# Normalising the convolved rows of the middle passes in channel layout

## The edit

It acts in passes 1 to 14; pass 0 and the last keep the old way. The transposes to token layout move to after the sixth of the eight ga groups and feed only the statistics. GpSimd works out each token's root and its product with the mean, SyncE writes these 4 KB to DRAM and reads them back to all 128 partitions (512 KB in SBUF) ahead of the a_out load, and VectorE multiplies by the root and subtracts the product in the channel layout, in eight instructions. ScalarE then applies gain, bias and SiLU. ScalarE's four normalising activations and the sixteen transposes back are gone. VectorE's order changes too: the last taps come before the end of fo1 instead of between the final norms, and the statistics ahead of three of those norms; GpSimd takes the root ahead of the output stores.

```diff
+    MID = range(1, n_prompt - 1)
...
+    crd = nc.dram_tensor("crd", [n_prompt, 2, TP], F32, kind="Internal").ap()
...
+        cs = sb("cs", [128, 2, 4], F32)
+        csb = sb("csb", [128, 2, TP], F32)
...
-            order += [("ga", m, i) for i in range(8 if more else 6) for m in M]
+            order += [("ga", m, i) for i in range(8 if t == 0 else 6) for m in M]
+            if t > 0:
+                order += yt_keys(t) + [("ga", t, i) for i in (6, 7)]
             if t == 0:
                 order += [("gb", S, i) for i in range(4)]
                 order += [("rowsum", 0, 0)]
@@ -349,17 +361,13 @@
                 order += [("gb", 0, i) for i in range(5, 8)]
                 order += [("gb", S, i) for i in range(4, 8)]
             elif more:
-                order += [("gb", m, i) for i in range(4) for m in M]
-                order += yt_keys(t)
-                order += [("gb", m, i) for m in M for i in range(4, 8)]
+                order += [("gb", t, i) for i in range(8)]
...
+            if key[0] == "yt" and key[1] in MID:
+                return s_sty, tcnt(key[1], 2 * key[2] + 1)
+            if key[0] == "yt" and key[1] == LAST:
+                return ev_["yt"], 3 + key[2] + 1
...
-                        if not more and hh * 4 + i == 6:
+                        if t > 0 and hh * 4 + i == 6:
...
                     gb_groups(t, 0)
-                    conv_rows(t)
                     gb_groups(t, 1)
                     gate_groups(t + 1, range(3))
                     spatial(t)
                     gate_groups(t + 1, range(3, 4))
-                    conv_channels(t)
                     lin_groups(t + 1)
...
-                pe.wait_ge(ev_["sa"], CNT[sa_keys(t)[-1]])
+                if t in MID:
+                    pe.wait_ge(s_ys, 4 * t)
+                else:
+                    pe.wait_ge(ev_["sa"], CNT[sa_keys(t)[-1]])
                 pe.wait_ge(ev_["sgu"], CNT[sgu_keys(t)[-1]])
...
+            def row_silu(t):
+                for cc in range(4):
+                    act.wait_ge(s_yn, 4 * (t - 1) + cc + 1)
+                    act.activation(out=sa[:, cc, 0:TP], in_=ycsb[:, cc, 0:TP], func=AF.Silu,
+                                   scale=col("ln_a_g", cc), bias=col("ln_a_b", cc)).then_inc(s_ys, 1)
...
                     for c in range(4, 8):
                         gb_sigmoid(t, c)
-                    conv_norm(t)
                     gate_sigmoids(t + 1, range(4))
-                    conv_silu(t)
+                    row_silu(t)
                     u_rows(t + 1)
...
+            def conv_scale(t):
+                dve.wait_ge(d_csb, 16 * t)
+                tok = lambda a: a.rearrange("p (i q) -> p i q", q=128)
+                root, shift = [csb[:, c, :].rearrange("p (q i) -> p i q", i=4) for c in range(2)]
+                for cc in range(5):
+                    if cc < 4:
+                        dve.tensor_tensor(out=tok(acc[:, cc, 0:TP]), in0=tok(ycsb[:, cc, 0:TP]),
+                                          in1=root, op=ALU.mult).then_inc(s_yr, 1)
+                    if cc > 0:
+                        dve.wait_ge(s_yr, 4 * (t - 1) + cc)
+                        dve.tensor_tensor(out=tok(ycsb[:, cc - 1, 0:TP]), in0=tok(acc[:, cc - 1, 0:TP]),
+                                          in1=shift, op=ALU.subtract).then_inc(s_yn, 1)
...
+                conv_to(t, len(TAPS[t]))
                 if t > 0:
-                    for j, x in enumerate(tiles(t - 1)):
-                        conv_to(t, 112 + 3 * j)
-                        if more:
-                            norm3(*x)
-                conv_to(t, len(TAPS[t]))
-                if more and t > 0:
+                    norm3(*tiles(t - 1)[0])
+                conv_stats(t)
+                if t in MID:
+                    for x in tiles(t - 1)[1:]:
+                        norm3(*x)
                     make_h(t + 1)
-                conv_stats(t)
-                if not more:
-                    norm3(*tiles(t - 1)[0])
-                conv_shift(t)
-                if not more:
-                    for x in tiles(t - 1)[1:]:
+                    conv_scale(t)
+                else:
+                    conv_shift(t)
+                    for x in tiles(t - 1)[1:] if t > 0 else []:
                         norm3(*x)
...
-                    conv_to(t + 1, 83 + 5 * j)
+                    conv_to(t + 1, 99 + 2 * j)
...
-                conv_to(t + 1, 106 if t + 1 < LAST else 114)
+                conv_to(t + 1, 118)
...
+                    conv_to(t + 1, 119 + i if m != S else 124)
...
+        def spread_conv(eng, t):
+            eng.wait_ge(s_cs, t)
+            eng.dma_start(out=crd[t].rearrange("c (q i) -> q c i", i=4), in_=cs[:]).then_inc(d_cso, 16)
+            eng.wait_ge(d_cso, 16 * t)
+            if t > 1:
+                eng.wait_ge(s_yn, 4 * (t - 1))
+            eng.dma_start(out=csb[:].rearrange("p c t -> p (c t)"),
+                          in_=crd[t].rearrange("c t -> (c t)").partition_broadcast(128)).then_inc(
+                              d_csb, 16)
...
+                if t in MID:
+                    if t > 1:
+                        pool.wait_ge(d_cso, 16 * (t - 1))
+                    pool.tensor_tensor(out=cs[:, 0, :], in0=ve[:, 0:4], in1=neg[:, 0:4],
+                                       op=ALU.pow).then_inc(s_lry, 1)
+                    pool.wait_ge(s_lry, t + 1)
+                    pool.tensor_tensor(out=cs[:, 1, :], in0=mv[:, 1, 0:4, 0], in1=cs[:, 0, :],
+                                       op=ALU.mult).then_inc(s_cs, 1)
+                    return
...
-                if t == LAST:
-                    conv_root(t)
+                conv_root(t)
                 for x in tiles(t - 1):
                     store_y(*x)
-                if t < LAST:
-                    conv_root(t)
...
+                if name == "a_lin" and t in MID:
+                    spread_conv(sp, t)
```

More of the change, by code:

```diff
@@ L243, in build_program @@
         d_rso = sem("d_rso")
+        d_cso = sem("d_cso")
+        d_csb = sem("d_csb")
         d_rsb = sem("d_rsb")
@@ L294, in build_program @@
         s_lny = sem("lnb_y")
+        s_cs = sem("y_root_shift")
+        s_yr = sem("y_scaled")
+        s_yn = sem("y_shifted")
+        s_ys = sem("y_silu")
         s_vnf = sem("vnf_done")
@@ L326, in sa_keys @@
         def sa_keys(t):
-            return [("sa", m, q) for m in ITERS[t] for q in range(2 if m != S else 1)]
+            return [("sa", m, q) for m in ITERS[t] if t not in MID for q in range(2 if m != S else 1)]
         order = [("rs0", m, 0) for m in ITERS[0]]
@@ L360, in build_program @@
             else:
-                order += yt_keys(t)
-                order += [("ga", t, i) for i in (6, 7)]
                 order += [("gb", t, i) for i in range(4)]
@@ L639, in conv_channels @@
             def conv_channels(t):
-                pe.wait_ge(ev_["yt"], CNT[yt_keys(t)[-1]])
+                pe.wait_ge(ev_["yt"], 3 if t == 0 else 5)
                 for m in ITERS[t]:
@@ L980, in conv_norm @@
                     k = SLOTS[m][i]
-                    act.wait_ge(s_lny, t + 1)
+                    act.wait_ge(s_lny, 1 if t == 0 else 2)
                     a = (i % 2) * 512
@@ L1565, in conv_root @@
                 pool.wait_ge(s_ey, t + 1)
+                if t in MID:
[7 more added lines that the diff above has]
+                    return
                 if t > 0:
-                    pool.wait_ge(ev_["yt"], CNT[yt_keys(t - 1)[-1]])
+                    pool.wait_ge(ev_["yt"], 3)
                 pool.tensor_tensor(out=lr[:, 1, 0:n], in0=ve[:, 0:n], in1=neg[:, 0:n],
```

## The program it belongs to

```python
h = rmsnorm(x, g_mix);  z = h @ w_in + b_in          # 1024 -> 4096: a_lin, a_gate, u, v, g_a, g_b
g_a, g_b = sigmoid(z[..., 2048:3072]), sigmoid(z[..., 3072:4096])
glu = a_lin * sigmoid(a_gate)
yc  = depthwise_causal(concat([conv_hist, glu]), w_dw, b_dw)        # 31 taps, 512 channels
y_a = silu(layernorm(yc, ln_a_g, ln_a_b)) @ w_a_out + b_a_out       # layernorm over the 512 channels
vn  = layernorm(v, ln_v_g, ln_v_b)
y_b = (u * spatial_gating(vn, w_s, b_s)) @ w_b_out                  # chunks of 128 frames
x = x + (g_a * y_a + g_b * y_b) @ w_o
gu = rmsnorm(x, g_ffn) @ w_ffn_in                                   # 1024 -> 2 * 2816
x = x + (silu(gu[..., :2816]) * gu[..., 2816:]) @ w_ffn_out
y = rmsnorm(x, g_final)    # also returned: last 30 rows of glu, and vn of the sample streams
```

## Where the time went without the edit

| | |
|---|---|
| three timed runs | 3406.67, 3687.05, 3990.47 us (median 3687.05) |
| profiled execution, its own time | 3371.6 us |
| its span on the slowest core | 3370.1 us (all cores 3364.1 to 3370.1) |
| granted TensorE clock of the cores | 0.995 to 0.997 |
| TensorE matmul busy | 3319.6 us, 99% of the span |
| VectorE, ScalarE, GpSimd busy | 74%, 30%, 8% |
| share of the chain that ended last | PE 95%, DVE 2%, DMA 1% |
| VectorE, a 128x512 f32 add (L1492) | 692 ns |
| VectorE, the final norm of one tile of 128 tokens, 128x1024 (L1291) | 1276 ns |
| VectorE, one of eight steps that make the next hidden tile (L1262) | 743 ns |
| ring load of 1 MB by SyncE; store of 512 KB by GpSimd (median to landing) | 6.2 us; 5.9 us |

### Profiler output for the unedited kernel

One profiled execution on the slowest core, in us unless ns is written; L12 is line 12 of the kernel. 1 busy time (PEld: TensorE's weight loads), 2 busy tenths in 40 slices (PEclk: granted clock), 3 DMA queues, 4 the chain that ended last, 5 costly groups with the idle time before them and its releaser, 6 DMA issues.

```text
span 3370.1 us, 51872 instructions; the slowest of 8 cores (3364.1 to 3370.1 us)
## 1 busy us (share of the span) xinstructions
PE 3319.6 (99%) x17102; PEld 1578.8 (47%) x17102; DVE 2479.1 (74%) x4040; ACT 1020.6 (30%) x1665; POOL 266.0 (8%) x378
## 2 busy tenths in 40 slices
PE   6999999999999999999999999999999999999999
PEld 3545444444444444444444444444444444444454
DVE  6566777677877778777677877777877777877752
ACT  3331332413323142332413333242332414333131
POOL 1000101001010000101001010100101001010100
PEclk9999999999999999999999999999999999999999
DMA  8999898677585776758676675777758677674655
GB/s 191 212 207 184 222 250 187 212 165 237 153 214 194 158 236 149 228 176 184 214 163 227 159 213 200 152 232 156 234 170 184 211 161 228 159 212 153 155 189 118
DMA packets 124483, 644.74 MB, mean 191 GB/s; under 512 B 14400, under 2 KB 15680, under 8 KB 76352
## 3 DMA queue, kind: packets, MB, share of 16 engines
q1 hardware_dynamic: 80592, 484.66, 43.9%
q0 software_dynamic: 43056, 155.73, 27.4%
q10 hardware_dynamic: 576, 1.05, 0.1%
HBM read 706.10 MB, written 59.01 MB: 227 GB/s over the span
## 4 chain that ended last, share of the span: by engine, by line
PE 95%; DVE 2%; DMA 1%; issue 1%; ACT 1%; POOL 0%; DVEq 0%; ACTq 0%; SPq 0%; POOLq 0%
PE ps L565 57%; PE ps L887 18%; PE ps L841 6%; PE ps L819 3%; PE ps L824 3%; PE ps L591 3%; PE ps L720 2%; PE ps L658 1%; PE ps L669 1%; DMA ring<-wts 0%; PE ps L648 0%; DMA rsb<-rsd 0%; PE ps L610 0%; PE ps L633 0%; PE ps L738 0%
## 5 line engine op out<-in xcount | busy, mean ns | idle before, releaser
L565 PE MATMUL ps<-hT,ring 128*128 128x512 bf16 (+1 forms) x9488 | 1977.2, 370 | 9.3 <-DVE hT L1262 4.8
L565 PEld LDWEIGHTS ps<-hT,ring 128*128 128x128 bf16 x9488 | 902.4, 98 | 1052.8 <-issue 18.0
L1164 DVE SCALAR_TENSOR_TENSOR acc<-gl,vcol,acc 128x512 f32<-128x512 bf16 x1769 | 1214.1, 749 | 0.0
L887 PE MATMUL ps<-ring,RR 128*128 128x512 bf16 x2772 | 600.9, 379 | 0.0
L1111 ACT ACTIVATE sgt<-ps 128x512 bf16<-128x512 f32 (+1 forms) x374 | 214.6, 578 | 824.3 <-PE ps L565 763.5
L887 PEld LDWEIGHTS ps<-ring,RR 128*128 128x128 bf16 x2772 | 271.1, 98 | 327.0 <-issue 0.4
L1466 DVE TENSOR_TENSOR RR<-ps,sgt 128x512 bf16<-128x512 f32 (+1 forms) x374 | 249.8, 668 | 184.4 <-PE ps L565 144.0
L898 ACT ACTIVATE RR<-ps,vcol 128x512 bf16<-128x512 f32 (+1 forms) x340 | 222.7, 670 | 237.4 <-PE ps L565 235.5
L1538 POOL DMA_DIRECT2D ring<-wts x126 | 92.2, 732 | 2280.9 <-PE ps L565 1988.3
L950 ACT ACTIVATE junk<-xa 128x1024 bf16<-128x1024 f32 x61 | 64.2, 1053 | 551.6 <-DVE xa L1492 551.6
L841 PE MATMUL ps<-ring,hT 128*128 128x512 bf16 x1040 | 227.6, 379 | 0.5 <-DVE hT L1433 0.5
(11 more groups left out here) (139 smaller groups left out, 1927.3 us busy)
## 6 DMA issues: line engine op xcount, KB each, us to landing
ring<-wscr SPq DMA_DIRECT2D x336, 1024.0 KB, 6.2
ring<-wts POOLq DMA_DIRECT2D x94, 1024.0 KB, 13.1
xa<-xp SPq DMA_DIRECT2D x64, 512.0 KB, 10.7
xT<-xt SPq DMA_DIRECT2D x15, 2048.0 KB, 15.3
yp<-xa POOLq DMA_DIRECT2D x60, 512.0 KB, 5.9
xst<-xp SPq DMA_DIRECT2D x58, 512.0 KB, 9.4
ring<-wts POOLq DMA_DIRECT2D x32, 768.0 KB, 11.5
wscr<-ring SPq DMA_DIRECT2D x23, 1024.0 KB, 11.8
```

The source lines that it names most:

```text
L565: ins = pe.matmul(psf(b, width(m)), lhsT=W[:, kc, w0:w0 + 128], rhs=h[:, kc, cols(m)], start=(kc == 0), stop=(kc == 7))
L887: ins = pe.matmul(psf(b), lhsT=RR[:, j, tcol(m, i)], rhs=W[:, kk, :], start=(j == 0), stop=(j == NJ - 1))
L1164: dve.scalar_tensor_tensor(out=dst, in0=src, scalar=w, in1=a, op0=ALU.mult, op1=ALU.add).then_inc(sig, 1)
```

## On the chip

The kernel now needs 1.3% more time.

The kernel became slower: 3418.82 us (median of 12 runs) against 3375.93 us for the kernel before, measured beside it (also 12 runs); the ratio is 1.013, with a 95% interval of 1.0113 to 1.0146, some 43 us. In some runs, before and after alike, one die or both show a lower clock and take longer, 3687.05 and 3990.47 us of the three times known before the prediction among them, and the ratios leave such runs out while the medians do not.

What follows compares the result with a forecast made beforehand. TensorE, busy 99% of the span, was taken to bound the kernel. 15 us of transposes saved less 5 for late passes gave 10 us, 0.3%: from the median of 3687 to 3675 us, range 3375 to 3890.

Steps and rivals of the forecast that it cites:

- the class of 82%: Whole kernel: time within 2% of before, chance 0.82; faster by over 2% had 0.04, slower by over 2% 0.14.
- What TensorE saves: Transposes back in the fourteen changed passes: 224 of 260 go, about 15 us of TensorE, with nothing added there.
- Statistics, root and small write: Chain to a_out, ga starting at 1575.9: statistics over at about 1591, root and product at 1594, small write 3 to 4 us.
- The broadcast: Second DMA of the round trip, beside the output stores: 8 to 9 us, values landing near 1606.
- The eight instructions: VectorE's multiplies and subtractions ahead of the spatial gate: 0.7 us each, from about 1606 to 1612.
- the likeliest case fits, with 1 or 2 us to spare: Before a_out: VectorE ends the spatial gate at 1618, a_out could start at 1619, so TensorE does not wait.
- The allowance of 5 us for late passes: Whole run: 5 us taken off the 15 us gain because some passes would be late.
- The strongest way to the other side: Before a_out: DMAs 10 to 11 us each, TensorE waits 8 us in fourteen passes; about 3% slower, 3790 us.

## Afterwards

### Why the prediction was wrong

**The outcome and its main cause.** The change was forecast to gain 10 us, 0.3%, with 82% on no change beyond 2%; it lost about 43 us, 1.3%. The time, 3418.82 us, lies in the stated range, 3375 to 3890, and the change in the class of 82%, because both are wide; that is luck, as the forecast of 3675 us started from 3687 for a kernel that took 3375.93 beside it, and the direction missed. The cause: the new chain from the statistics to the operand of a_out runs through VectorE, and VectorE gets past it some 3 us too late. TensorE then waits for the spatial gate's product, 35 us over the run on the slowest core, and behind most of these pauses its clock falls. When the output stores were held until the broadcast had landed, the only edit, the kernel took 3372.51 us, 1.0005 times the kernel before; with VectorE not waiting for the round trip from pass 2 on it took 3370.97 us.

**What TensorE saves: about right.** Forecast were 15 us, from 1.06 us for sixteen transposes in fourteen passes. With the stores held, and with VectorE not waiting for the round trip, passes 2 to 14 took 200.62 us against 201.52 before: 0.90 us each, 12.6 in fourteen.

**Statistics, root and small write: right.** The root and product were put 18 us behind the start of ga, and came 18.4 behind it (1624.8 after 1606.4). The small write was put at 3 to 4 us and took 3.0.

**The broadcast: the step that it would take 8 to 9 us beside the output stores failed by 1 to 2 us.** It took 10.2 in the pass read, 9.9 as the median, and 5.3 when the 2 MB of output stores, which the change itself lets GpSimd issue at the same moment, came after it, and with them the 2 MB of input loads that wait for them. The prediction had the stores in this term but not the input loads, which SyncE issued 3.1 us behind the broadcast in the pass read; in a pass where they came only after it had landed, it took 6.5 us with the stores beside it. No run parts the two. The Trainium skill, "DMA: Bandwidth & Descriptors", section on queues, rings and completion order, says that each DMA engine serves the queues it has work for in turn, packet by packet; the fall from 9.9 to 5.3 us agrees with it.

**The eight instructions: the step that took them at 0.7 us each failed.** They took 1083 ns and 8.0 us together, not the 6 allowed. The figure was that of an f32 add with contiguous operands; here one operand is read with a step of four floats. With that operand contiguous they took 685 ns, 4.8 us together, and the kernel 1.0033 times what it took before. The Trainium skill, "SBUF — State Buffer", section on the DMA port swizzle, puts an SBUF line at 16 bytes and says that accesses need at least two hits in a line for full bandwidth; a step of four floats has one, and 1083 against 685 ns agrees.

**The margin: the step that "the likeliest case fits, with 1 or 2 us to spare" failed by these two together.** In the middle pass read, the broadcast landed 31.9 us behind the start of ga where 30 was forecast, the instructions took 2 us more, and the gate took 6.2 us where 5.8 was put in (in the trace of before, too, it runs from 1610.14 to 1616.35). So VectorE left the gate 46.1 us behind that start, where 42 was forecast, and TensorE was free for a_out at 43.6. Holding the stores took 4.6 us off the broadcast and contiguous operands 3.2 us off the instructions; each is more than the 2.8 us by which a_out was late, which is why either remedy alone nearly restores the time. The allowance of 5 us for late passes took lateness for an exception; on the slowest core TensorE waited in front of a_out in 11 passes.

**The clock: a cost that the prediction put at nothing without a reason.** A pause of 2.81 us was followed by a stretch of 3.5 us at a granted clock of 0.54, with a_out's groups at twice their time. Against the run with held stores, whose TensorE instructions are the same, core 5 was busy 18.1 us longer (3328.5 against 3310.4) and idle 30.7 us longer (88.0 against 57.3): over a third of the loss is clock, not waiting. Filled with 1.7 us of matmuls whose result nobody reads, in each pass, the pause shrank to 0.92 us, the clock stayed at 1.00, and the kernel took 3413.44 us, 1.0133 times before, in spite of 24 us of added work. The length of the pause alone does not tell whether the clock falls: in passes 2 to 14 it fell in eight of ten passes with a pause of more than 1 us, once at 2.15 us, and once it stayed at 1.00 behind 2.81 us. The Trainium skill, "TensorE: Matmul & The Clock Gate", section on why this matters for your kernels, advises against idle gaps between bursts of matmuls, as TensorE then goes back to the lower clock; the fall to 0.54 behind the pause of 2.81 us agrees.

**The strongest way to the other side: right mechanism, wrong sizes.** It had both DMAs at 10 to 11 us, a wait of 8 us in each of fourteen passes, and 3% lost. The small write stayed fast, so the waits in front of a_out were at most 2.9 us on the slowest core; the slower instructions and the clock, which it did not have, made up part of it. Its chance of 14% was for over 2%, and 1.3% is less.

**Where the gain went when nothing is late.** With waits gone from passes 2 to 14 the kernel equals the one before and is not 13 us faster. On core 5 of the run with held stores these passes gave back 11.7 us (13 times 0.90) and pass 1 took 9.6 us more, 247.8 against 238.2. There the trace shows TensorE waiting 3.7 us for the gate in front of lin and 2.8 us for the v weights, neither of which it does before, with matmuls at half rate behind each of them; a wait of 2.6 us for a weight load that GpSimd issues stands between them, and before it is there too, with 2.8 us. The gate is not needed for this loss: on cores 0, 3, 4 and 7 of that run TensorE does not wait for it in pass 1, but waits 6.7 to 10.0 us for GpSimd's weight load in front of a_out (before, no core waits more than 2.8 us for it), and pass 1 takes 239.4 to 244.6 us, against 233.3 to 238.0 on the same cores before.

The trace also shows what the prediction left out here. SyncE issues its loads one after the other, and in pass 1 of core 5 of the run with held stores the next weight load stands behind the round trip and is issued at 385.16 us; before, that load went at 376.01 us. From 380 to 390 us the core moves 145 GB/s, where it moved 307 before (the last number of each line, first before, then in that run; ahead of it the granted clock and the DMA share):

```profile
380.00:390.00 10.00, 10.00 (x60) 1.00 1.02 307
```

```profile
380.00:390.00 10.00, 10.00 (x48) 1.00 0.92 145
```

That these held-up loads cause the later waits for weights is read from the trace and not shown: no run changed pass 1 alone.

### What to carry to other kernels

Work taken off the bottleneck engine pays only if the path that replaces it ends in time: lay every link from its input to its consumer on the timeline of one pass, and take a margin of 1 or 2 us in 44 as none when two of the links are DMAs. Look at the loads behind a round trip too, if the engine that issues it waits for its first half, as SyncE does here. Price a vector instruction by a row with its access pattern, not only its shape, and look for what else is issued at the moment of a latency-bound DMA: moving the bulk stores, and with them the input loads that wait for them, behind the small transfer here made it 4.6 us faster and cost nothing that could be measured. On a busy TensorE pauses of 2 to 3 us have to be priced with the slow matmuls that follow most of them, here at more than half as much again (18.1 us beside 30.7).

### What the runs showed of the hardware

- A vector multiply or subtraction of 128x512 with one f32 operand read at a step of four floats takes 1083 ns, with the same operand contiguous 685 ns.
- Transposes that read bf16 columns at a step of four tokens have the duration of contiguous ones, 219 ns, and left the pass at 200.6 us when nothing was late.
- A broadcast of 4 KB to 128 partitions lands in 5.3 us (median, slowest core) when 2 MB of stores from another queue and the 2 MB of loads that wait for them come after it, and in 9.9 us beside them.
- After a pause of 2.81 us TensorE was granted 0.54 of its clock for 3.5 us, and after another of the same length all of it; after one of 0.92 us it was granted all of it.
